# Down-projection weights loaded as four consecutive rows per partition, and the inner columns of the expert written in that order

## The chip, the cores and the metric

One core of one Trainium2 chip runs the whole program. The metric is the device time of one execution in microseconds, lower is better; the median of a few runs is compared.

## What is computed

One decoder layer for 288 tokens (256 of a prompt, 32 of 8 sample sequences): a token mixer with four gated-delta heads and four GLA heads, then a mixture of 32 experts of which each token uses four, then a final norm. All of it is in float32. The part that the change touches is one expert:

```python
def expert_block(args):
    xe, e = args
    gu = xe @ w_up[e] + b_up[e]                       # (rows, 2048)
    gate = jnp.minimum(gu[:, :D_FF], SWIGLU_LIMIT)    # 7.0
    up = jnp.clip(gu[:, D_FF:], -SWIGLU_LIMIT, SWIGLU_LIMIT)
    act = (up + 1.0) * gate * jax.nn.sigmoid(SWIGLU_ALPHA * gate)
    return act @ w_down[e] + b_down[e]                # w_down[e]: 1024 inner rows x 1024
```

The sum over the 1024 inner columns of `act` may be taken in any order, if `act` and the rows of `w_down` are ordered alike.

## The kernel before, in words

The program is written by hand, one instruction stream for each engine, with semaphores between them. The token mixer fills the first 340 us. Then comes the loop over 16 pairs of experts; an expert takes up to 64 token rows at a time (`CAP`), and with these inputs one round over all 32 experts is enough. The last part adds the last pair's rows and normalizes.

**Weights.** An expert's weights are 12 MB, in six units of 2 MB: four of `w_up` (u = 0 to 3) and two of `w_down` (u = 4 and 5). Each unit has its own slot of 16 KB per partition in the tile `ring`, and SyncE loads unit u of the next expert as soon as TensorE has read that slot for the last time for this one (`load_unit`, L311; the waits are on `w_used`, `p_up` and `p_yd`). So a load may take nearly the time of one expert until it is needed. `w_up` is already read as consecutive rows: partition p holds rows 8p to 8p+7, and a unit is 16 KB in a row for each partition. `w_down` is read with inner row 128k + p on partition p, four values of k in a unit, so that each partition gets four separate rows of 4 KB.

**One pair on TensorE.** `up(i, 0)` (L862 the bias, L876 the matmuls) writes 128x512 results into bank 0 (the gate half) and bank 1 (the up half); the 64 token rows stand on partitions 0 to 63 for the inner columns 0 to 511 and on partitions 64 to 127 for 512 to 1023. Then come three transposes of the gating matrix, the first two scatter matmuls of the pair before (L856), `act_t` (four 128x128 transposes of `gu[:, 1]`, recorded at L473, the line of the helper that transposes), the other four scatter matmuls, `down(i, 0)` (L862 and L896) and `up(i, 1)`. For the pair's second expert the order is: `gather(0)` (12 matmuls at L905 that select the next pair's token rows, from a tile that is read with a step of eight elements), `act_t`, `gather(1)`, `down(i, 1)`.

**One expert on VectorE.** `swiglu(i, q)`: when `up` is done, two clamps out of PSUM (L1355 to `gu[:, 0]`, L1356 to `gu[:, 1]`), a product (L1359), a second product with the sigmoid that ScalarE made of `gu[:, 0]` (L1362, the one that `act_t` waits for), then two small copies that pick bias rows (L1350, L1347). For the first expert of a pair `gain(i)` follows in VectorE's queue: six additions into the tokens (L1374), for each of which a scatter matmul of TensorE waits, since scatter has two banks to alternate between. Then the next pair's gating is built (L1381 to L1394).

`down` reads `aT[:, k, ...]`, the transposed activations of inner columns 128k to 128k+127 within each half, as the stationary operand, against `w[:, k, h, :]` of the slot.

Of the kernel before, what the change touches and what calls it, by code (L numbers as in the profile page):

```python
# [5 lines left out]
P = 128  # L6
F32 = mybir.dt.float32
I32 = mybir.dt.int32
ALU = mybir.AluOpType
# [27 lines left out]
def program(nc, a, o):  # L37
    ctx = ExitStack()
    with ctx:
# [3 lines left out]
        def sem(name):  # L43
            return ctx.enter_context(nc.semaphore(name))

        bank = [ctx.enter_context(nc.psum_tensor(f"bank{i}", [P, 512], F32)) for i in range(8)]

        def cut(base, at, *shape):

            n = 1  # L50
            for s in shape:
                n *= s
            v = base[:, at:at + n]
            if len(shape) == 2:
                v = v.rearrange("p (a b) -> p a b", a=shape[0])
            if len(shape) == 3:
                v = v.rearrange("p (a b c) -> p a b c", a=shape[0], b=shape[1])
            return v

        UNIT = 4096
        ring = sb("ring", [P, 6 * UNIT])
        slot = [ring[:, i * UNIT:(i + 1) * UNIT] for i in range(6)]
# [43 lines left out]
        gu = cut(xb, 2 * D, 2, 512)  # L107
# [97 lines left out]
        WSLOT = [3, 4, 2, 1, 5, 0]  # L205
# [16 lines left out]
        sems = {n: sem(n) for n in names}  # L222
# [22 lines left out]
        def bc(ap, *shape):  # L245
            return ap.broadcast_to(list(shape))

        def samples(ap):

            return ap.rearrange("p (b j) -> p b j", b=NB)  # L250

        @block.sync
        def _(sp):
# [13 lines left out]
            for u in range(7):  # L267
                if u >= 2:
                    sp.wait_ge(sems["p_proj"], 1 + 4 * (u - 1))
                dst = slot[1 + u % 2].rearrange("p (k n) -> p k n", k=KT)  # L270
# [14 lines left out]
            for u in range(2):  # L285
                sp.wait_ge(sems["p_proj"], (25, 29)[u])
                dst = slot[2 - u].rearrange("p (k n) -> p k n", k=KT)
# [10 lines left out]
            sp.dma_start(x2[0:SMP, 2, :], a["x_sample"].rearrange("b s d -> (b s) d")).then_inc(sems["x_again"], 16)  # L298

            up = a["w_up"][0].rearrange("e (p k) n -> e p (k n)", p=P)  # L300
            dn = a["w_down"][0].rearrange("e (k p) n -> e p k n", p=P)

            def load_unit(e, u):

                dst = slot[WSLOT[u]]
                if u < 4:
                    src = up[e, :, UNIT * u:UNIT * (u + 1)]
                else:
                    dst = dst.rearrange("p (k n) -> p k n", k=4)
                    src = dn[e, :, 4 * (u - 4):4 * (u - 4) + 4, :]  # L310
                sp.dma_start(dst, src).then_inc(sems[f"ld_w{u}"], 16)  # L311

            sp.wait_ge(sems["osq_ok"], 3)
            sp.wait_ge(sems["p_oT"], 1)
            load_unit(0, 0)
            load_unit(0, 1)
            sp.wait_ge(sems["p_proj"], 33)
            load_unit(0, 2)
            sp.wait_ge(sems["p_proj"], 37)  # L320
            load_unit(0, 3)
# [12 lines left out]
            with sp.Fori(1, rounds * E_N) as m:  # L334
                e = m % E_N
# [5 lines left out]
            for t in range(NTT):  # L341
                sp.wait_ge(sems["y_fin"], t + 1)
                dst = o[0][0, P * t:P * (t + 1), :] if t < 2 else o[1].rearrange("b s d -> (b s) d")
# [4 lines left out]
        def _(g):  # L348
# [34 lines left out]
            for u in range(3):  # L383

                g.wait_ge(sems["proj_ok"], 1 + 4 * (u + 1))
                d, raw = cs[:, 4 * u:4 * u + 4, :], raws[u % 2]
                g.tensor_copy(d[:, :, 0:3], raw[:, :, SEQ:SEQ + 3])
                for n in range(4):
                    r = samples(raw[:, n, HEAD + SEQ:RAW])
                    i = g.tensor_copy(samples(d[:, n, 3:27]), r[:, :, NS:NS + HEAD])  # L390
                c.done(i, "cs_ok")
# [557 lines left out]
        def _(v):  # L949
# [16 lines left out]
            for t in range(NTT):  # L966
                n = TN[t]
# [13 lines left out]
            def conv(u):  # L981
                v.wait_ge(sems["proj_ok"], 1 + 4 * (u + 1))
                old = cT[:, 4 * u:4 * u + 4, :]
                raw, ce = raws[u % 2], ces[u % 2]
                c.done(v.memset(raw[:, :, 0:HEAD], 0.0), "v_step")
                for n in range(4):
                    c.done(v.tensor_copy(samples(raw[:, n, HEAD + SEQ:RAW])[:, :, 0:HEAD], samples(old[:, n, :])), "v_step")
                for i in range(4):
                    for n in range(4):
                        w = vecT[:, 8 + 12 * i + 4 * u + n:9 + 12 * i + 4 * u + n]  # L990
                        if i == 0:
                            c.done(v.tensor_scalar(ce[:, n, 0:CW], raw[:, n, 0:CW], w, None, ALU.mult), "v_step")
                        else:
                            tap = v.scalar_tensor_tensor(out=ce[:, n, 0:CW], in0=raw[:, n, i:i + CW], scalar=w,
                                                         in1=ce[:, n, 0:CW], op0=ALU.mult, op1=ALU.add)
                            if i == 3 and n == 3:
                                c.done(tap, "conv_lin")
                            else:
                                c.done(tap, "v_step")
                v.wait_ge(sems["conv_sig"], u + 1)  # L1000
                e = raw[:, :, 0:CW]
                c.done(v.tensor_tensor(convT[:, :, 0:SEQ], ce[:, :, 0:SEQ], e[:, :, 0:SEQ], ALU.mult), "v_step")
                at = HEAD + SEQ
                for n in range(4):
                    r = lambda b: b[:, n, at:RAW].rearrange("p (b j) -> p b j", b=NB)[:, :, 0:NS]
                    i = v.tensor_tensor(convT[:, n, SEQ:T].rearrange("p (b j) -> p b j", b=NB), r(ce), r(raw), ALU.mult)
                c.done(i, "conv_ok")
# [49 lines left out]
            def hd(ap):  # L1057
                return ap.rearrange("p (a d) -> p a d", d=P)
# [17 lines left out]
            for t in range(NTT):  # L1076
                if t == 1:
                    g_diffs(2)
                n = TN[t]
                q, k, vv = (hd(qkv[0:n, t, QK * j:QK * (j + 1)]) for j in range(3))  # L1080
# [10 lines left out]
            for t in range(NTT):  # L1091
                n = TN[t]
                m = upi[:] if t < 2 else upis[:]
                c.done(v.tensor_tensor(Dtt[t], Dtt[t], bc(m.unsqueeze(1), n, H, n), ALU.mult), "d_ok")
            for t in range(NTT):
                n = TN[t]
# [7 lines left out]
            for t in range(NTT):  # L1104
                n = TN[t]
# [14 lines left out]
            for t in range(NTT):  # L1120
                n = TN[t]
                k = hd(qkv[0:n, t, QK:2 * QK])
# [36 lines left out]
            for k, (l, t) in enumerate(INV):  # L1159
                n = TN[t]  # L1160
# [143 lines left out]
            for t in range(NTT):  # L1304
                n = TN[t]
# [7 lines left out]
            for t in range(NTT):  # L1313
                n = TN[t]
# [25 lines left out]
            for t in range(NTT):  # L1340
                n = TN[t]
# [3 lines left out]
            def pick_gu(e):  # L1345

                v.tensor_copy(sel_gu, bc(ident[:, bass.ds(e * 4, 4)].unsqueeze(2), P, 4, CAP)).then_inc(sems["sel_ok"], 1)  # L1347

            def pick_dn(e):
                v.tensor_copy(sel_dn, bc(ident[:, bass.ds(e * 2, 2)].unsqueeze(2), P, 2, CAP)).then_inc(sems["sel_ok"], 1)  # L1350

            def swiglu(i, q):
                at = q + 1
                v.wait_ge(sems["p_up"], i * 2 + at)
                v.tensor_scalar(gu[:, 0], bank[0][:], 7.0, None, ALU.min).then_inc(sems["gu_ok"], 1)  # L1355
                v.tensor_scalar(gu[:, 1], bank[1][:], 7.0, -7.0, ALU.min, ALU.max).then_inc(sems["gu_cl"], 1)  # L1356
                v.wait_ge(sems["gu_ok"], i * 2 + at)
                v.wait_ge(sems["gu_cl"], i * 2 + at)
                v.scalar_tensor_tensor(out=gu[:, 1], in0=gu[:, 1], scalar=1.0, in1=gu[:, 0], op0=ALU.add, op1=ALU.mult).then_inc(sems["ta_ok"], 1)  # L1359
                v.wait_ge(sems["ta_ok"], i * 2 + at)  # L1360
                v.wait_ge(sems["sig_ok"], i * 2 + at)
                v.tensor_tensor(gu[:, 1], gu[:, 1], sg, ALU.mult).then_inc(sems["act_ok"], 1)  # L1362

                e = i % PAIRS * 2 + q
                pick_dn(e)
                pick_gu(e + 1 if q == 0 else (i + 1) % PAIRS * 2)
# [47 lines left out]
            with v.Fori(0, rounds * PAIRS) as i:  # L1414
                swiglu(i, 0)
                gain(i)

                v.wait_ge(sems["p_S"], i + 2)
                gates_of((i + 1) % PAIRS).then_inc(sems["pp_ok"], 1)
                token_rows(i * 2 + 3, i * 3 + 6)  # L1420
                swiglu(i, 1)
# [11 lines left out]
            for t in range(NTT):  # L1433
                n = TN[t]
# [230 lines left out]
```

## Time and profile before

| | before |
|---|---|
| median of 3 runs | 1429.75 us (1429.18 to 1437.18) |
| profiled execution, its span | 1429.6 us |
| TensorE busy | 1370.5 us, 96% |
| TensorE weight loads (beside the matmuls) | 727.7 us |
| VectorE busy | 380.7 us, 27% |
| ScalarE busy | 222.8 us |
| GpSimd busy | 72.7 us |
| SyncE's DMA queue, share of 16 engines' span | 75.1% |
| moved by DMA | 434.16 MB in 74982 packets |
| mean granted TensorE clock | 0.982 |

The engines are read together: a busy share says little by itself, and the wait that ends last before the bounding engine's next instruction says what a change is worth. In rows of grouped instructions a line reads: source line, engine, operation, tile written, tile read, shape, count, busy time and mean duration of one, idle time of the engine before them and what ended it.

### The profile page before, as it was taken

To read this page: it belongs to the slowest core of one execution; us is meant where nothing else is said; L and a number is where in the kernel's file an instruction comes from. 1 tells how busy PE (TensorE), PEld (TensorE's weight loads), DVE (VectorE), ACT (ScalarE), POOL (GpSimd) and SP (SyncE) were. 2 spreads that over 40 slices of the span, in tenths; PEclk is the share of its full clock that TensorE was granted. 3 is DMA by queue.
4 is the path that set the end of the run, shared out by engine and by line. 5 is a ranking of instruction groups with operands and counts; after the bars stand their busy time and mean duration, and the time that the engine had idled before them with its cause. 6 is when DMAs were issued, how large, how long until landed. Compare 5 with 4: busy or idle time off the path is not lost.

```text
span 1429.6 us, 16035 instructions
## 1 busy us (share of the span) xinstructions
PE 1370.5 (96%) x6413; PEld 727.7 (51%) x6413; DVE 380.7 (27%) x825; ACT 222.8 (16%) x458; POOL 72.7 (5%) x113
## 2 busy tenths in 40 slices
PE   5999999798999999999999999999999999999997
PEld 3768887576353534435353535353443535353534
DVE  2676753434202031220202020203122020202023
ACT  2143333211010101010101101010101010110101
POOL 5010021223000000000000000000000000000000
PEclk9999998798999999999999999999999999999999
DMA  9332011455889898989989898989898988989880
GB/s 247 119 118 64 1 60 59 170 183 178 359 360 407 358 407 359 410 355 389 358 357 407 355 409 357 407 359 409 357 408 359 389 358 356 404 358 409 358 339 34
DMA packets 74982, 434.16 MB, mean 304 GB/s; under 512 B 8126, under 2 KB 14346, under 8 KB 58572
## 3 DMA queue, kind: packets, MB, share of 16 engines
q1 hardware_dynamic: 73820, 430.11, 75.1%
q0 software_dynamic: 1136, 3.71, 1.0%
q8 instruction: 16, 0.26, 0.1%
q14 instruction: 10, 0.08, 0.0%
HBM read 428.91 MB, written 4.88 MB: 303 GB/s over the span
## 4 chain that ended last, share of the span: by engine, by line
PE 88%; DVE 8%; issue 1%; ACT 1%; POOL 1%; DMA 0%; DVEq 0%; SPq 0%; ACTq 0%; POOLq 0%
PE bank L876 31%; PE bank L896 15%; PE bank L905 14%; PE bank L862 6%; PE bank L856 5%; PE bank L525 3%; PE bank L617 3%; PE bank L807 2%; PE bank L473 2%; PE bank L637 1%; PE bank L674 1%; DVE xb L1359 1%; DVE xb L1355 1%; PE bank L683 1%; PE bank L604 1%
## 5 line engine op out<-in xcount | busy, mean ns | idle before, releaser
L876 PE MATMUL bank<-ring,xb 128*64 128x512 f32 x2048 | 444.9, 592 | 0.0
L876 PEld LDWEIGHTS bank<-ring,xb 128*64 128x64 f32 x2048 | 147.3, 137 | 292.2 <-issue 292.2
L1355 DVE TENSOR_SCALAR xb<-bank 128x512 f32<-128x512 f32 x32 | 22.1, 692 | 844.3 <-PE bank L876 844.3
L896 PE MATMUL bank<-ring,zg 128*64 128x512 f32 x1024 | 225.2, 592 | 0.0
L905 PEld LDWEIGHTS bank<-zg,ob 128*128 128x128 f32 x816 | 196.8, 334 | 13.3 <-issue 13.3
L905 PE MATMUL bank<-zg,ob 128*128 128x128 f32 x816 | 201.4, 404 | 0.0
L896 PEld LDWEIGHTS bank<-ring,zg 128*64 128x64 f32 x1024 | 73.6, 137 | 146.2 <-issue 146.2
L856 PE MATMUL bank<-xb,bT 128*128 128x512 f32 (+1 forms) x204 | 98.4, 611 | 5.8 <-DVE qkv L1374 4.5
L862 PE MATMUL bank<-hT 128*64 128x512 f32 x384 | 94.9, 601 | 0.8 <-ACT xb L1605 0.8
L1610 ACT ACTIVATE zg<-xb 128x512 f32<-128x512 f32 x32 | 20.1, 630 | 460.2 <-DVE xb L1355 460.2
L525 PE MATMUL bank<-hT,ring 128*128 128x288 f32 x320 | 81.0, 414 | 0.0
L1374 DVE TENSOR_TENSOR qkv<-qkv,bank 128x512 f32<-128x512 f32 (+1 forms) x102 | 68.2, 682 | 40.4 <-PE bank L856 40.4
L1618 ACT COPY xb<-bank 64x512 f32<-64x512 f32 x64 | 37.1, 579 | 236.2 <-PE bank L896 235.4
L525 PEld LDWEIGHTS bank<-hT,ring 128*128 128x128 f32 x320 | 61.3, 193 | 17.7 <-issue 0.8
L462 POOL TENSOR_TENSOR rst<-rst,mhalf 128x1 f32<-128x1 f32 x3 | 2.6, 883 | 1075.4 <-DVE rst L1425 1075.3
L856 PEld LDWEIGHTS bank<-xb,bT 128*128 128x128 f32 (+1 forms) x204 | 27.9, 161 | 52.9 <-DVE qkv L1374 36.6
L862 PEld LDWEIGHTS bank<-hT 128*64 128x64 f32 x384 | 24.6, 136 | 52.2 <-issue 50.3
L617 PE MATMUL bank<-hT,ring 128*128 128x288 f32 x128 | 42.9, 451 | 0.1
L473 PE MATMUL bank<-ident,xb 128*128 128x128 f32 x152 | 27.0, 299 | 13.6 <-DVE xb L1362 7.3
L1612 ACT COPY zg<-bank 128x512 f32<-128x512 f32 x32 | 18.7, 585 | 114.9 <-PE bank L473 114.9
L473 PEld LDWEIGHTS bank<-ident,xb 128*128 128x128 f32 x152 | 20.0, 163 | 30.1 <-DVE xb L1362 20.5
L807 PE MATMUL bank<-zg,ring 128*128 128x288 f32 x128 | 34.6, 429 | 0.5 <-DVE zg L1229 0.5
(344 smaller groups left out, 892.9 us busy)
## 6 DMA issues: line engine op xcount, KB each, us to landing
ring<-in_w_up SPq DMA_DIRECT2D x128, 2048.0 KB, 12.1
ring<-in_w_down SPq DMA_DIRECT2D x64, 2048.0 KB, 9.5
ring<-in_w_in SPq DMA_DIRECT2D x7, 2048.0 KB, 8.3
ring<-in_w_out SPq DMA_DIRECT2D x2, 2048.0 KB, 7.9
ring<-in_state_gdn SPq DMA_DIRECT2D x4, 512.0 KB, 9.9
out<-ring POOLq DMA_DIRECT2D x1, 2048.0 KB, 12.1
xb<-in_x_prompt SPq DMA_DIRECT2D x1, 1024.0 KB, 5.2
sls<-in_state_gla SPq DMA_DIRECT2D x4, 256.0 KB, 7.1
```

What stands on the lines that cost most here:

```text
L473: return pe.transpose(out, src, ident[0:n, 0:n])
L525: i = pe.matmul(bank[at % 4][:, 0:T], w[:, k, n * P:(n + 1) * P], hT[:, k, :], start=k == 0, stop=k == KT - 1)
L617: i = pe.matmul(bank[0][:, 0:T], w[:, k, n * P:(n + 1) * P], hT[:, k, :], start=k == 0, stop=k == KT - 1)
L807: i = pe.matmul(bank[at % 4][:, 0:T], w[:, k, n * P:(n + 1) * P], zg[:, k, :], start=k == 0, stop=k == KT - 1)
L856: pe.matmul(bank[banks[at]][0:TN[t], :], S[:, TO[t]:TO[t] + TN[t]], yr[:, 512 * j:512 * (j + 1)], start=True, stop=True).then_inc(sems["p_ ...
L862: pe.matmul(bank[b][CAP * h:CAP * (h + 1), :], row_of[:, h, :], bias, start=True, stop=False, skip_group_check=True)
L876: last = pe.matmul(bank[g][CAP * h:CAP * (h + 1), :], xeT[:, k, q * CAP:(q + 1) * CAP], w[:, kk, g, h, :], start=False, stop=k == KT - 1, ...
L896: last = pe.matmul(bank[3][CAP * h:CAP * (h + 1), :], aT[:, k, CAP * (u - 4):CAP * (u - 3)], w[:, k, h, :], start=False, stop=u == 5 and k ...
L905: last = pe.matmul(bank[4 + j][:, n * P:(n + 1) * P], lhs, G[:, t, :], start=t == 0, stop=t == NTT - 1)
L1355: v.tensor_scalar(gu[:, 0], bank[0][:], 7.0, None, ALU.min).then_inc(sems["gu_ok"], 1)
L1374: v.tensor_tensor(d, d, bank[banks[at]][0:TN[t], :], ALU.add).then_inc(sems["sc_ok"], 1)
L1618: act.copy(yr[CAP * q:CAP * (q + 1), 512 * h:512 * (h + 1)], bank[3][CAP * h:CAP * (h + 1), :]).then_inc(sems["yb_ok"], 1)
```

## The change

`load_unit` reads `w_down` with a view in which partition p of half h holds the four consecutive rows 512h + 4p to 512h + 4p + 3, one run of 16 KB in place of four of 4 KB. Chunk k of the slot then holds inner row 512h + 4p + k on partition p, where it held 512h + 128k + p. So that `aT` has the same order, the two clamps write inner column 4m + k of their half to place 128k + m of `gu`: they read the bank in its order and write with an innermost step of 128 elements (512 B), four steps, then the next m. All that follows reads `gu` and `sg` as before. No instruction is added, removed or moved on any engine.

```diff
+        def by_cols(ap):
+
+            return ap.rearrange("p (m k) -> p m k", k=4)
+
+        def by_rows(ap):
+
+            return ap.rearrange("p (k m) -> p m k", k=4)
+
...
-            dn = a["w_down"][0].rearrange("e (k p) n -> e p k n", p=P)
+            dn = a["w_down"][0].rearrange("e (h p k) n -> e h p (k n)", h=2, k=4)
 
             def load_unit(e, u):
 
-                dst = slot[WSLOT[u]]
-                if u < 4:
-                    src = up[e, :, UNIT * u:UNIT * (u + 1)]
-                else:
-                    dst = dst.rearrange("p (k n) -> p k n", k=4)
-                    src = dn[e, :, 4 * (u - 4):4 * (u - 4) + 4, :]
-                sp.dma_start(dst, src).then_inc(sems[f"ld_w{u}"], 16)
+                src = up[e, :, UNIT * u:UNIT * (u + 1)] if u < 4 else dn[e, u - 4]
+                sp.dma_start(slot[WSLOT[u]], src).then_inc(sems[f"ld_w{u}"], 16)
...
-                v.tensor_scalar(gu[:, 0], bank[0][:], 7.0, None, ALU.min).then_inc(sems["gu_ok"], 1)
-                v.tensor_scalar(gu[:, 1], bank[1][:], 7.0, -7.0, ALU.min, ALU.max).then_inc(sems["gu_cl"], 1)
+                v.tensor_scalar(by_rows(gu[:, 0]), by_cols(bank[0][:]), 7.0, None, ALU.min).then_inc(sems["gu_ok"], 1)
+                v.tensor_scalar(by_rows(gu[:, 1]), by_cols(bank[1][:]), 7.0, -7.0, ALU.min, ALU.max).then_inc(sems["gu_cl"], 1)
```

VectorE's order at the head of the loop over pairs, before the change (`xb` holds `gu`; `zg` holds the sigmoid, `hT` the bias pickers, `qkv` the tokens):

```order
L1355 TENSOR_SCALAR xb<-bank 128x512
L1356 TENSOR_SCALAR xb<-bank 128x512
L1359 SCALAR_TENSOR_TENSOR xb<-xb 128x512
L1362 TENSOR_TENSOR xb<-xb,zg 128x512
L1350 ISA
L1350 COPY hT<-ident 128x128
```

The same place of the change, where each line number is higher by three:

```order
L1358 TENSOR_SCALAR xb<-bank 128x128x4
L1359 TENSOR_SCALAR xb<-bank 128x128x4
L1362 SCALAR_TENSOR_TENSOR xb<-xb 128x512
L1365 TENSOR_TENSOR xb<-xb,zg 128x512
L1353 ISA
L1353 COPY hT<-ident 128x128
```

Nothing has moved; the two clamps have a form of 128 by four elements in place of 512 in a row, and what reads their result is as it was.

## Rows read from the trace of the kernel before

**Rows 1.** The page's span and the busy time of TensorE.

```profile
span 1429.6 us, 16035 instructions
...
PE 1370.5 (96%) x6413; PEld 727.7 (51%) x6413; DVE 380.7 (27%) x825; ACT 222.8 (16%) x458; POOL 72.7 (5%) x113
```

**Rows 2.** Busy time by stretches, here that of the loop; columns as headed.

```profile
core 0: us, PE busy (x) PEld busy (x) DVE busy (x) ACT busy (x) POOL busy (x), PEclk, DMA share, GB/s
...
376.00:1406.00 1030.00, 1018.97 (x4462) 463.63 (x4461) 178.01 (x421) 115.80 (x186) 0.00 (x0) 1.00 0.91 372
```

**Rows 3.** TensorE's waits, longest sum first: sum in us, times, longest.

```profile
PE bank L473 <- DMA vrow<-in_gla_norm_w: 7.8, 1, 7.8
PE bank L473 <- DVE xb L1362: 7.3, 16, 0.5
...
PE bank L856 <- DVE qkv L1374: 4.5, 16, 0.3
```

**Rows 4.** The last-ending chain around a pair's first expert: start, us, what.

```profile
700.14 0.69 DVE xb L1355
700.84 0.61 DVE xb L1356
...
701.54 0.70 DVE xb L1359
...
702.26 0.16 DVE xb L1362
...
703.01 0.29 DVE hT L1347
703.29 0.61 DVE qkv L1374
...
703.95 3.82 PE bank L856 x8
```

**Rows 5.** Timeline of the same pair's second expert: start, us, engine, line, operation.

```profile
731.02 5.97 PE L905 MATMUL bank<-zg,ob 128*128 128x128 f32 x24
...
733.25 0.69 DVE L1362 TENSOR_TENSOR xb<-xb,zg 128x512 f32<-128x512 f32 x1
...
736.83 0.60 PE L473 MATMUL bank<-ident,xb 128*128 128x128 f32 x4
```

**Rows 6.** Groups of VectorE's instructions by line and shape: busy us, mean ns.

```profile
L1355 DVE TENSOR_SCALAR xb<-bank 128x512 f32<-128x512 f32 x32 | 22.1, 692 | 844.3 <-PE bank L876 844.3
...
L987 DVE COPY ob<-cT 128x24 f32<-128x24 f32 x8 | 1.5, 184 | 0.3
...
L1006 DVE TENSOR_TENSOR convT<-ob 128x32 f32<-128x32 f32 x8 | 1.0, 188 | 0.1
```

**Rows 7.** VectorE's memsets by line: ns min/median/max, first and last start.

```profile
L954 DVE MEMSET ss<- x1: 78/78/78, 1.5 to 1.5; 128x24 f32 x1
...
L957 DVE MEMSET resets<- x1: 298/298/298, 1.9 to 1.9; 128x288 f32 x1
...
L960 DVE MEMSET resets<- x1: 65/65/65, 2.6 to 2.6; 128x8 f32 x1
```

**Rows 8.** The page's weight loads of 128x128, then two selects of GpSimd's timeline.

```profile
L905 PEld LDWEIGHTS bank<-zg,ob 128*128 128x128 f32 x816 | 196.8, 334 | 13.3 <-issue 13.3
...
L856 PEld LDWEIGHTS bank<-xb,bT 128*128 128x128 f32 (+1 forms) x204 | 27.9, 161 | 52.9 <-DVE qkv L1374 36.6
...
16.43 0.66 POOL L378 TENSOR_SCALAR_AFFINE_SELECT mu<-mu 128x64 int32<-128x64 int32 x1
...
30.49 0.24 POOL L378 TENSOR_SCALAR_AFFINE_SELECT ml<-ml 128x64 int32<-128x64 int32 x1
```

**Rows 9.** Time from issue to landing of the `w_down` loads, us.

```profile
DMA to landing us min/median/max: 7.7/9.5/18.1
```

**Rows 10.** SyncE's timeline at two `w_down` issues, then the chain at their use.

```profile
712.38 3.82 SPq L311 DMA_DIRECT2D ring<-in_w_down  x2
...
744.15 6.87 PE bank L896 x32
```

## The prediction, written before the changed kernel was run

> **What bounds the kernel now.** I read the busy times first. The profiled execution spans 1429.6 us, of which TensorE is busy 1370.5 [rows 1]. In the stretch of the loop over expert pairs, from 376 to 1406 us, it is busy 1018.97 of 1030 us at the full granted clock (1.00, the level of 2.4 GHz), while the DMA engines are 91% busy and move 372 GB/s [rows 2]. Both shares are high, and only one of them can set the time. The waits of TensorE decide which. In the whole answer the only DMA that TensorE ever waits for is a small load at the start, once; none of its rows names `ring`, where the expert weights land. What it waits for in the loop is VectorE: 16 times the last product of the activation (L1362), 0.5 us at most, and 16 times an addition into the tokens (L1374), 0.3 us at most [rows 3]. So the weights arrive early, TensorE is the bound, and VectorE holds it at one place in each pair.
>
> The chain that ended last shows that place. When the first expert's `up` matmuls end, the chain leaves TensorE and goes through VectorE: clamp, clamp, product, product, a small copy, the first addition, and back to TensorE's scatter matmul at 703.95, some 3.8 us after the first clamp began at 700.14 [rows 4]. TensorE has two scatter matmuls and the gating transposes to fill most of that, but whatever VectorE's part grows by, the scatter matmul at its end comes later by. That place is passed 16 times.
>
> For the second expert of a pair it is otherwise. The first half of `gather` keeps TensorE busy from 731.02, and the transposes that need the activation start only at 736.83, while L1362 started at 733.25 and took 0.69, so it was done at 733.94 [rows 5]. VectorE is 2.9 us early there.
>
> **The load.** Per unit, 512 runs of 4 KB become 128 runs of 16 KB. The bytes, the slots, the waits ahead of each issue and the order in SyncE's queue stay. Two issues follow each other within 3.82 us from 712.38, and the matmuls that read the first of the two units start at 744.15 [rows 10]. A landing takes 9.5 us in the median and 18.1 at the longest [rows 9]. Even the longest ends at 730.5, and leaves 744.15 - 712.38 - 18.1 = 13.7 us. A landing that gets quicker hands TensorE nothing, because TensorE doesn't wait for it; one that gets slower costs nothing until it is longer than 31.8 us. The next loads in SyncE's queue are issued when TensorE frees their slots, not when these land, so they don't move either. What hides this edit is that the unit is asked for one whole expert ahead. Priced: 0 us. Below nothing I exclude for the same reason, no wait is there to be shortened. DMA share and packet count should fall, the time should not.
>
> **The two clamps.** Each writes 512 elements per partition at one address after another in 0.692 us (32 of L1355) [rows 6]. Afterwards each element goes 512 B from the one before. The trace has no VectorE instruction that writes 512 elements so, hence bounds.
>
> From below: nothing. The source is read as before and no element is saved, so a gain has no cause. The rows nearest in kind speak for nothing too. L954 and L957 set 24 and 288 elements in a row in 78 and 298 ns, (298 - 78)/264 = 0.83 ns for each; by that line eight elements take 78 - 16 x 0.83 = 65 ns. L960 sets eight elements that are 16 B apart, and takes 65 ns [rows 7]. And L987 writes 24 elements in eight runs of three with 28 B from run to run, in 184 ns, where L1006 writes 32 in a row in 188 ns [rows 6]: the eight jumps leave no mark that can be seen. Both are small, and neither has a step of 512 B.
>
> From above: twice the time. The one place of this program where a wide operation walks SBUF with a large step is the gather: its weight load of 128 columns, read eight elements apart, takes 334 ns where the one of scatter, read in a row, takes 161 [rows 8]. That is a read, on another engine, but 173 ns more for 128 elements is 1.35 ns an element, and for 512 elements 0.69 us, so a clamp would take 1.38 us. Farther still stand two selects of GpSimd on 64 elements, 0.66 us where single elements alternate with gaps and 0.24 where they don't [rows 8]: 6.6 ns an element, 3.4 us for a clamp. It reads and writes with a step and tests each element by its place, and I take it for a property of that engine's select; I keep it out of the range and name what it would be: past the 2.9 us of the second expert it would cost (6.7 + 3.8) x 16 = 168 us.
>
> I take nothing for the extra cost. It is nearest to the two VectorE rows that write, and the source is a bank in float32, where the clamp already makes one element at a time: a copy with no special speed has none to lose.
>
> The Trainium skill has a rule against this change: the page "SBUF — State Buffer", section "Door 1: The DMA port swizzle (why `[64,N]` ≈ `[32,N]`)", says that SBUF is reached in lines of 16 bytes, that an access needs two hits on a line to hide the memory's latency, and that each access to a new line pays. By it every element of the new clamps would pay, and the weight loads of the gather agree with it; the memset L960, a new line for each element, does not. Its sum would be that of the first rival below. The page "VectorE: DVE Perf Modes", section "Mode 1× (REGULAR) — the baseline", says the opposite for this engine: the plain mode takes odd steps and PSUM operands at one result a cycle. Its sum is mine.
>
> **The sum.** Against the profiled execution's own 1429.6 us: load 0, first expert's clamps 2 x 0 x 16 = 0, second expert's 0 (hidden under `gather`, and with 2.9 us to spare). That gives 1429.6; the median of the runs stands 0.15 above the span, so 1429.7.
>
> **The rivals.**
> 1. *The write with a step costs as much again.* Slower. For the first expert both clamps stand one after the other on the chain, 2 x 0.69 = 1.38 us, and the product, the small copies, the first addition and with it the scatter matmul behind them all move by that. For the second expert 1.38 us is less than 2.9 and costs nothing. ScalarE's sigmoid starts after the first clamp and moves by 0.69 only, so it doesn't end last. 16 x 1.38 = 22.1 us: 1451.8 us, 1.5% slower. For it: the weight loads of rows 8. Against: rows 7 and the jumps of L987. It decides from 14.3/(16 x 2) = 0.45 us a clamp, where it passes 1%; with a partial price, say a quarter as much again (0.17 us), it is 5.5 us and 1435, inside 1%. Chance 0.22 for the doubling and its neighbourhood, 0.07 for a partial price.
> 2. *The long runs collide or arrive late.* The loop already uses 91% of the DMA engines. If runs of 16 KB made the units of `w_down`, or the `w_up` units behind them, land later than 31.8 us after the issue, TensorE would wait. For it only the high share; against it 13.7 us to spare in the worst landing of 64, and that `w_up` is loaded in runs of 16 KB already. If all landings took 15 us more than the longest, it would be 1.3 us in each of 32 experts, 42 us: 1471. Chance 0.03.
> 3. *The load was the bound after all*, and fewer runs speed the loop. All of TensorE's idle time in the loop is 1030 - 1019 = 11 us, and rows 3 give 7.3 + 4.5 of it to VectorE. So at most about 1 us could be won by loads: 1428.7, not a gain that can be told. A faster kernel would need VectorE's chain to be shorter. Chance of faster by over 1%: 0.02.
> 4. *The longer runs are cut up again* and nothing changes in the DMA rows. Then the time is still the forecast's; it is no case of its own for the time.
>
> **How the numbers follow.** The forecast (no price on either side) has 0.66, the partial price 0.07, the doubling 0.22, late loads 0.03, faster 0.02. About 1% is what a measurement of this kernel can tell from no change. Faster by over 1%: 0.02. Within 1%: 0.66 + 0.07 = 0.73. Slower by over 1%: 0.22 + 0.03 = 0.25. Without the doubling the range would hold 0.73, short of 8 in 10, so it reaches to 1452; below, 1427 covers the spread of the lower runs and the 1 us of rival 3. The likeliest case alone would be 1428 to 1431.
>
> **What would show each step.** Right: the clamps' groups (L1358 and L1359 now) still show about 692 and 681 ns each; TensorE's waits for the last product and the first addition still sum to 7.3 and 4.5 us; no wait of TensorE names `ring`; packets fall by 64 x (512 - 128) = 24576, to about 50400; the landing of `w_down` is at most a little shorter. Wrong in the first rival's way: clamps near 1.38 us, TensorE's waits at those two places longer by 1.4 us a pair, and the second expert's transposes still without a wait. Wrong in the second's: a DMA named as what ended a wait of TensorE at L876 or L896. What would make the prediction wrong is above all a price of 0.45 us or more on each clamp.

## The result, and the profile after

The changed kernel takes 1440.67 us in the median of 19 runs (1433.94 to 1448.72), the kernel before, on the same chips, 1430.36 us (1426.94 to 1437.96). The ratio is 1.0073, with a 95% interval of 1.0055 to 1.0090: slower by about 10.4 us. The forecast was 1429.7 us and no change. The kernel is slower instead, by more than the interval leaves to chance. The time lies in the stated range only because the range was stretched to 1452 for the doubled clamp; the forecast's own working did not lead there.

The page of the changed kernel, whose line numbers are higher by three, answers to [rows 1] and [rows 6]:

```profile
span 1437.7 us, 16035 instructions
...
PE 1367.9 (95%) x6413; PEld 726.0 (50%) x6413; DVE 402.2 (28%) x825; ACT 223.0 (16%) x458; POOL 72.9 (5%) x113
...
DMA packets 50407, 434.16 MB, mean 302 GB/s; under 512 B 8127, under 2 KB 14347, under 8 KB 25805
```

As many instructions as before, 24575 packets fewer, and 21.5 us more work on VectorE. Its groups by line and shape (busy us, mean ns of one) say where:

```profile
L1359 DVE TENSOR_SCALAR xb<-bank 128x512 f32<-128x512 f32 x32 | 34.0, 1063 | 0.0
L1358 DVE TENSOR_SCALAR xb<-bank 128x512 f32<-128x512 f32 x32 | 33.6, 1050 | 833.9 <-PE bank L879 833.9
...
L1362 DVE SCALAR_TENSOR_TENSOR xb<-xb 128x512 f32<-128x512 f32 x32 | 22.2, 692 | 3.3
```

The two clamps went from 692 and 681 ns to 1050 and 1063; the product behind them, whose tiles and steps did not change, still takes 692. Of TensorE's waits (sum in us, times, longest) one has grown against [rows 3]:

```profile
PE bank L476 <- DVE xb L1365: 17.7, 16, 1.1
...
PE bank L859 <- DVE qkv L1377: 4.5, 16, 0.3
```

The wait for the last product went from 7.3 to 17.7 us, by 10.4; that for the first addition stayed at 4.5, and the only DMA that TensorE waits for is still the one small load ahead of the loop. The chain of a pair's first expert (start, us, what) against [rows 4]:

```profile
634.17 1.04 DVE xb L1358
635.21 0.91 DVE xb L1359
...
636.21 0.70 DVE xb L1362
...
638.62 3.82 PE bank L859 x8
```

From the first clamp to the first scatter matmul behind it pass 4.45 us where it was 3.81: 0.64 more, and 16 x 0.64 = 10.2 us. The clamps' records grew by 0.36 and 0.38, 0.74 together; 0.1 of that does not show on the chain because the second clamp starts before the first one's record ends (0.89 us after its start now, 0.61 before).

One thing helps in all that follows. Executions differ by some microseconds in the part before the loop, though the program there is the same: in the rows below the loop starts between 363.5 and 375.1 us. The starts of the first and of the last first-clamp of the loop stand in one row of each trace, and their distance leaves that part out. Before, then after (min/median/max ns, first and last start):

```profile
L1355 DVE TENSOR_SCALAR xb<-bank x32: 691/692/692, 368.3 to 1394.9; 128x512 f32<-128x512 f32 x32
```

```profile
L1358 DVE TENSOR_SCALAR xb<-bank x32: 1032/1048/1064, 366.1 to 1403.1; 128x512 f32<-128x512 f32 x32
```

1026.6 and 1037.0 us. All 10.4 us of the result are in the loop. I call this distance the loop's length below; it holds all 16 passes of a pair's first expert.

### The profile page after: what moved, and what is told of

Same layout as the page of the kernel before. It is cut to its first block, busy times and chain, and to the rows that moved or that the text cites. A ratio compares the mean times of both kernels' runs of the same rounds, so it can differ in the third digit from the quotient of the medians.

```text
span 1437.7 us, 16035 instructions
## 1 busy us (share of the span) xinstructions
PE 1367.9 (95%) x6413; PEld 726.0 (50%) x6413; DVE 402.2 (28%) x825; ACT 223.0 (16%) x458; POOL 72.9 (5%) x113
## 4 chain that ended last, share of the span: by engine, by line
PE 88%; DVE 8%; issue 1%; ACT 1%; POOL 1%; DMA 0%; DVEq 0%; SPq 0%; ACTq 0%; POOLq 0%
PE bank L879 31%; PE bank L899 15%; PE bank L908 14%; PE bank L865 6%; PE bank L859 5%; PE bank L528 3%; PE bank L620 2%; PE bank L810 2%; PE bank L476 2%; DVE xb L1358 1%; DVE xb L1359 1%; PE bank L640 1%; PE bank L677 1%; DVE xb L1362 1%; PE bank L686 1%
## 5 line engine op out<-in xcount | busy, mean ns | idle before, releaser
L1358 DVE TENSOR_SCALAR xb<-bank 128x512 f32<-128x512 f32 x32 | 33.6, 1050 | 833.9 <-PE bank L879 833.9
L528 PEld LDWEIGHTS bank<-hT,ring 128*128 128x128 f32 x320 | 61.2, 193 | 17.7 <-issue 0.8
L476 PE MATMUL bank<-ident,xb 128*128 128x128 f32 x152 | 27.0, 299 | 23.7 <-DVE xb L1365 17.7
```

The costliest lines, as they stand in the source:

```text
L476: return pe.transpose(out, src, ident[0:n, 0:n])
L528: i = pe.matmul(bank[at % 4][:, 0:T], w[:, k, n * P:(n + 1) * P], hT[:, k, :], start=k == 0, stop=k == KT - 1)
L1358: v.tensor_scalar(by_rows(gu[:, 0]), by_cols(bank[0][:]), 7.0, None, ALU.min).then_inc(sems["gu_ok"], 1)
```

## The experiments

**Which half of the change costs.** Theory A: the write with a step. Rival B: the 16 KB runs have a share. Two kernels each keep one half. They leave out the matching order of columns and rows, so their sums pair wrong values; no instruction, size or wait differs from those of the halves they keep. The cut diff gives the lines that matter.

```diff
 # clamps alone: the clamps of the change, with the loads of before
-            dn = a["w_down"][0].rearrange("e (h p k) n -> e h p (k n)", h=2, k=4)
+            dn = a["w_down"][0].rearrange("e (k p) n -> e p k n", p=P)
...
 # load alone: the load of the change, with
-                v.tensor_scalar(by_rows(gu[:, 0]), by_cols(bank[0][:]), 7.0, None, ALU.min)
+                v.tensor_scalar(gu[:, 0], bank[0][:], 7.0, None, ALU.min)
```

(and the same for the second clamp.)

> The clamps of the change with the loads of before: inner columns and down rows no longer stand in one order, so the sum of products is of wrong pairs; all instructions, sizes and waits are those of the change. Theory A (the write with a step of 512 B is the whole cost): each clamp takes 1.05 to 1.06 us as in the changed kernel, the chain of a pair's first expert is 0.73 us longer, 16 x 0.73 = 11.7 us, ratio to before 1.007 to 1.008. Rival B (the 16 KB runs share the cost, by traffic into SBUF that slows VectorE's writes): clamps shorter than in the changed kernel, toward 0.69 us, ratio under 1.004.

> The loads of the change with the clamps of before (again the pairing of columns and rows is wrong, nothing is left out). Theory A: clamps at 0.692 and 0.681 us, ratio 1.000 within 0.001, landing of the down units about 9.0 us. Rival B: a ratio of 1.003 or more, or VectorE's instructions of 512 elements above 0.70 us.

The clamps alone: ratio 1.0068 (1.0044 to 1.0092), loop 1037.0 us, 10.4 more where 11.7 were expected, since that sum left out the overlap of the two clamps. The clamps are as in the change:

```profile
L1363 DVE TENSOR_SCALAR xb<-bank x32: 1032/1048/1064, 371.1 to 1408.1; 128x512 f32<-128x512 f32 x32
```

The load alone: ratio 0.9993 (0.9969 to 1.0016), loop 1026.6 us, clamps at 692:

```profile
L1358 DVE TENSOR_SCALAR xb<-bank x32: 691/692/692, 371.2 to 1397.8; 128x512 f32<-128x512 f32 x32
```

The two halves add up to the whole without a remainder: 10.4 and 0.0 us. Rival B falls, and with it the load as a cause. The load of `w_down` lands after 8.9 us in the median and 17.4 at the longest here, against 9.5 and 18.1 [rows 9], and nobody waits for it.

**Which expert of the pair pays.** The step in the clamps for one of the two experts only, with the loads of before (the order of that expert's columns does not match the rows of `w_down`; the second clamp has the same edit, and the second kernel has `q == 1`):

```diff
-                v.tensor_scalar(by_rows(gu[:, 0]), by_cols(bank[0][:]), 7.0, None, ALU.min)
+                v.tensor_scalar(*((by_rows(gu[:, 0]), by_cols(bank[0][:])) if q == 0 else (gu[:, 0], bank[0][:])), 7.0, None, ALU.min)
```

> Loads of before; the clamps write with the step for a pair's first expert only (order of columns wrong there). Theory A with the chain as it was read: the whole cost, 11.7 us, ratio 1.007 to 1.008. Rival C (the cost comes in half from each expert, the cover of gather being smaller than read): ratio about 1.004.

> Loads of before; the step for a pair's second expert only. Theory A: 0.73 us lies inside the 2.9 us that gather leaves, ratio 1.000 within 0.001, with 16 clamps of each line at 1.05 us in the trace. Rival C: ratio about 1.004.

First expert only: ratio 1.0064 (1.0043 to 1.0085), loop 1406.1 - 369.1 = 1037.0 us. Second only: 0.9976 (0.9954 to 0.9998), loop 1390.7 - 364.0 = 1026.7 us. TensorE's waits for the last product, first kernel and then second:

```profile
PE bank L481 <- DVE xb L1370: 17.6, 16, 1.1
```

```profile
PE bank L481 <- DVE xb L1370: 7.3, 16, 0.5
```

So the chain was read rightly: the whole cost comes through the first expert, and `gather` covers what the second expert's clamps grow by. The second kernel's ratio lies under 1 by a little more than its interval; its loop is as long as before's to 0.1 us, so the difference is not in the part that was changed.

**What the write costs, by itself.** Single instructions behind the last store of the kernel before, where no DMA runs and nothing else is busy: 25 kinds of VectorE instruction of 512 elements, each issued twice (21 are clamps, the others a product, a copy and two memsets), then a copy on ScalarE in six ways, twice each. The whole ran once; the two of a kind agree within 3 ns, except for the clamps from SBUF to SBUF, where they differ by up to 37. The tile `ring` is free there.

```diff
+            v.wait_ge(sems["st_out"], 48)
+            c.done(v.tensor_scalar(ring[:, 0:512], bank[0][:], 7.0, None, ALU.min), "v_step")
...
+            c.done(v.tensor_scalar(ring[:, 0:512].rearrange("p (k m) -> p m k", k=4)[:, 0:128, :], bank[0][:].rearrange("p (m k) -> p m k", k=4), 7.0, None, ALU.min), "v_step")
```

> The kernel before, with single instructions added behind its last store, when no DMA runs and the other engines are done: VectorE's clamp of 512 elements with 25 ways to read and write, twice each, then six copies on ScalarE. 
Rows of VectorE, in this order: written in a row; with steps of 8, 16, 32, 512 and 516 bytes; in runs of two elements:

```profile
L1440 DVE TENSOR_SCALAR ring<-bank x1: 691/691/691, 1429.1 to 1429.1; 128x512 f32<-128x512 f32 x1
...
L1442 DVE TENSOR_SCALAR ring<-bank x1: 691/691/691, 1430.5 to 1430.5; 128x512 f32<-128x512 f32 x1
...
L1444 DVE TENSOR_SCALAR ring<-bank x1: 1053/1053/1053, 1432.0 to 1432.0; 128x512 f32<-128x512 f32 x1
...
L1446 DVE TENSOR_SCALAR ring<-bank x1: 1072/1072/1072, 1434.2 to 1434.2; 128x512 f32<-128x512 f32 x1
...
L1454 DVE TENSOR_SCALAR ring<-bank x1: 1024/1024/1024, 1442.7 to 1442.7; 128x512 f32<-128x512 f32 x1
...
L1458 DVE TENSOR_SCALAR ring<-bank x1: 1025/1025/1025, 1446.9 to 1446.9; 128x512 f32<-128x512 f32 x1
...
L1464 DVE TENSOR_SCALAR ring<-bank x1: 691/691/691, 1453.3 to 1453.3; 128x512 f32<-128x512 f32 x1
```

Theory A1 holds: 8 bytes cost nothing (so the form with two nested steps isn't what costs), every step from 16 to 1024 bytes costs 0.32 to 0.38 us, whether a power of two or not, so A2 falls; and with no DMA in flight the step of 512 bytes takes 1.024 us where the loop shows 1.050 and 1.063, so A3 falls too, with 0.03 to 0.04 us left to whatever else runs in the loop. Two elements written side by side and then a jump cost nothing. This is the rule of 16-byte lines of the Trainium skill, "SBUF — State Buffer", section "Door 1: The DMA port swizzle (why `[64,N]` ≈ `[32,N]`)", with its two hits on a line. The rows agree with it for this write: 691 ns with two elements on a line, 1053 with one.

Other rows of the same kernel tell why the forecast missed it. A memset in a row, one with the step of 512 bytes, a clamp that reads the bank with a step of 512 bytes and writes in a row, and a clamp from SBUF to SBUF, in a row and with the write step:

```profile
L1482 DVE MEMSET ring<- x1: 485/485/485, 1466.5 to 1466.5; 128x512 f32 x1
...
L1484 DVE MEMSET ring<- x1: 485/485/485, 1468.1 to 1468.1; 128x512 f32 x1
...
L1470 DVE TENSOR_SCALAR ring<-bank x1: 691/691/691, 1457.6 to 1457.6; 128x512 f32<-128x512 f32 x1
...
L1472 DVE TENSOR_SCALAR ring<-ring x1: 428/428/428, 1459.1 to 1459.1; 128x512 f32<-128x512 f32 x1
...
L1474 DVE TENSOR_SCALAR ring<-ring x1: 680/680/680, 1460.0 to 1460.0; 128x512 f32<-128x512 f32 x1
```

A memset doesn't pay at all, and the forecast had taken a memset for the price of a clamp. A read from PSUM doesn't pay either. The clamp from SBUF to SBUF pays too, but less: 0.25 us on 0.43.

**How the price grows, and with what.** A second kernel of the same kind, with widths from 8 to 512 elements and other steps.

> As the first probe: single VectorE instructions behind the last store of the kernel before. Theory (a write in SBUF that leaves the 16-byte line pays about 0.69 ns, and two in a line don't): step of 12 bytes between row and 16-byte time or equal to it, 20 bytes 1.05 us; with 8, 16, 32, 64, 128 and 256 elements a price that grows by 0.7 ns an element. If a buffer takes up the first writes, few elements cost nothing and the price sets in later, which would be why small rows of the trace showed none. Reading PSUM with steps of 16 and 32 bytes: 0.691 us.

Eight elements in a row and with a step of 16 bytes; 64 likewise; then 512 with steps of 12 and 20 bytes; then a product of two SBUF operands in a row, and one whose first operand is read with a step of 16 bytes:

```profile
L1450 DVE TENSOR_SCALAR ring<-bank x1: 167/167/167, 1437.4 to 1437.4; 128x8 f32<-128x8 f32 x1
...
L1452 DVE TENSOR_SCALAR ring<-bank x1: 172/172/172, 1437.8 to 1437.8; 128x8 f32<-128x8 f32 x1
...
L1462 DVE TENSOR_SCALAR ring<-bank x1: 226/226/226, 1440.0 to 1440.0; 128x64 f32<-128x64 f32 x1
...
L1464 DVE TENSOR_SCALAR ring<-bank x1: 270/270/270, 1440.5 to 1440.5; 128x64 f32<-128x64 f32 x1
...
L1446 DVE TENSOR_SCALAR ring<-bank x1: 830/830/830, 1433.5 to 1433.5; 128x512 f32<-128x512 f32 x1
...
L1448 DVE TENSOR_SCALAR ring<-bank x1: 1067/1067/1067, 1435.2 to 1435.2; 128x512 f32<-128x512 f32 x1
...
L1478 DVE TENSOR_TENSOR ring<-ring x1: 692/692/692, 1445.7 to 1445.7; 128x512 f32<-128x512 f32 x1
...
L1482 DVE TENSOR_TENSOR ring<-ring x1: 1062/1062/1062, 1448.0 to 1448.0; 128x512 f32<-128x512 f32 x1
```

The price starts with the first elements (5 ns for 8, 44 for 64, 0.7 ns an element), so no buffer hides it in small instructions; the memset is exempt at 64 elements too (112 ns both ways). The product shows that a read from SBUF with the step pays as a write does, 1062 ns against 692.

The clamps out of the bank fit one account, whatever their width: an element costs 1.04 ns ((691 - 226)/448), a new line about 1.75 ns ((1053 - 270)/448 at the step of 16 bytes), and the larger sum decides. Four elements with a step of 12 bytes touch three lines: 3 x 1.75 - 4 x 1.04 = 1.09 ns for each four, 0.14 us in all, and the row shows 0.14 (830 against 692). Two elements on a line: 2.08 ns against 1.75, nothing. This account is worked out from these rows, not seen in any counter. It has two limits: steps from 64 to 1024 bytes take 1011 to 1037 ns, a little less than it gives, and the clamp from SBUF to SBUF with its 680 ns doesn't fit it.

**The same reordering at other places.** Three kernels with the loads of the change and columns and rows in matching order. The last product reorders once instead of both clamps (it writes to `gu[:, 0]`, and the transposes read that); the transposes read their source with the step; each clamp walks in the other order and puts the step on the bank's side. In the first two the clamps write in a row. One line of each edit is shown:

```diff
 # last product
-                v.tensor_tensor(gu[:, 1], gu[:, 1], sg, ALU.mult)
+                v.tensor_tensor(by_rows(gu[:, 0]), by_cols(gu[:, 1]), by_cols(sg), ALU.mult)
 # transposes
-                    last = turn(bank[2][:, j * P:(j + 1) * P], gu[:, 1, j * P:(j + 1) * P], P)
+                    last = turn(bank[2][:, j * P:(j + 1) * P], by_cols(gu[:, 1])[:, :, j], P)
 # read side, against the change
-                v.tensor_scalar(by_rows(gu[:, 0]), by_cols(bank[0][:]), 7.0, None, ALU.min)
+                v.tensor_scalar(gu[:, 0].rearrange("p (k m) -> p k m", k=4), bank[0][:].rearrange("p (m k) -> p k m", k=4), 7.0, None, ALU.min)
```

> Loads as in the change, clamps in a row; the reordering is made once, by the last product (read in a row, written with the step to the free half of gu), so the result is that of the reference. Theory A: one write of two pays, 0.36 less a little, so 16 x 0.33 = 5 us, ratio 1.0035. Rival (the two operands read from SBUF hide it, or make it dearer): 1.000 or 1.007.

> Loads as in the change, clamps and products in a row; the four transposes of each expert read their source with a step of four elements (16 bytes). The result is that of the reference. If the weight loads of these transposes pay as those of the gather do (334 ns in place of about 163), four of them cost up to 4 x 0.17 = 0.68 us in each of 32 experts, 22 us, ratio up to 1.015; if the other transposes' matmuls cover them, about 1.000 to 1.003.

> The change with its loads, but each clamp walks in the other order: it reads the bank with a step of four elements (16 bytes) and writes gu in a row; the same elements end in the same places. In the probe reads from PSUM with steps of 8 and 512 bytes took 0.691 us. Theory (only where the write goes matters): clamps at 0.69 us, first to last first-clamp start 1026.6 us as before, ratio 1.000 within 0.001. Rival (a step of 16 bytes in PSUM pays, as the rule of 8-byte lines for PSUM would have it for this engine too): clamps near 1.05 us and ratio 1.007.

The last product: ratio 1.0026 (1.0004 to 1.0049), loop 1397.0 - 366.3 = 1030.7 us, so 4.1 us, a little under the 5 expected. The product takes 1.051 us in its group; TensorE's wait for it rose by 5.5 us (7.3 to 12.8) and its wait for the first addition fell by 1.4 (4.5 to 3.1), which is the difference.

The transposes: ratio 1.0014 (0.9994 to 1.0034), loop 1390.8 - 363.8 = 1027.0 us, 0.4 more than before. The weight loads of that line, the helper's, went from 162 to 218 ns in the mean over 144, of which 128 are these transposes, but a weight load runs beside the matmul ahead of it, and TensorE's busy time in the loop rose by only 1.9 us (1014.8 to 1016.8). Its wait for the first addition fell by 1.5 of that (4.5 to 3.0), which leaves the 0.4. The feared 22 us did not come.

The read side: ratio 1.0001 (0.9981 to 1.0022), and the clamp's row is that of before, with a loop of 1026.6 us:

```profile
L1358 DVE TENSOR_SCALAR xb<-bank x32: 691/692/693, 375.1 to 1401.7; 128x512 f32<-128x512 f32 x32
```

That is the change without its cost; the gain that is left is none. It also closes the argument: same loads, same elements in the same places, same instruction, and only the order in which it walks differs.

**What the place is worth.** Since VectorE's chain is what TensorE waits for, two kernels shorten it, on the kernel before. In the first VectorE's two small copies come after the first two additions. In the second, besides, the picker of down's bias is made before the clamps, and TensorE issues the bias matmuls of the first expert's `down` ahead of the transposes that wait.

```diff
...
                 swiglu(i, 0)
-                gain(i)
+                gain(i, range(2))
+                picks(i, 0)
+                gain(i, range(2, 6))
 # second kernel, besides
+                v.wait_ge(sems["w_used"], i * 8 + 1)
+                pick_dn(i % PAIRS * 2)
                 swiglu(i, 0)
...
                 scatter(i, range(2))
+                pe.wait_ge(sems["sel_ok"], i * 4 + 2)
+                start(3, sel_dn, b_dn)
                 act_t(i * 2 + 1)
...
```

> The kernel before, but for a pair's first expert VectorE's two small copies (the bias pickers) come after the first two additions instead of ahead of them. If the chain of VectorE sets this place, the first scatter matmul behind the transposes starts when these end (703.67 in the trace of before) and not at 703.95: 0.28 x 16 = 4.5 us less, ratio 0.997. If something else ends last there: 1.000.

> The kernel before with VectorE's two bias pickers moved as in the run with later picks, and the two bias matmuls pairs of the first expert's down issued ahead of the activation's transposes, which wait for VectorE (the picker of down's bias is made before the clamps). TensorE's idle 0.45 us a pair there is filled: against the run with later picks 16 x 0.45 = 7.2 us less, in all about 12 us less than before, ratio 0.992. Rival: the transposes end later by what the bias matmuls take beyond the idle time and the scatter matmul is late by it, which gives back what was won: 0.997.

The first: ratio 0.9967 (0.9943 to 0.9990). The second: 0.9914 (0.9884 to 0.9945), median 1420.1 us, the fastest kernel of the study, faster than the kernel before and the changed one. Their loops, by a clamp's row each (in the first kernel that of the second clamp, which stands in the same two places of the loop):

```profile
L1356 DVE TENSOR_SCALAR xb<-bank x32: 680/681/683, 372.8 to 1394.0; 128x512 f32<-128x512 f32 x32
```

```profile
L1358 DVE TENSOR_SCALAR xb<-bank x32: 691/692/693, 363.5 to 1375.5; 128x512 f32<-128x512 f32 x32
```

1021.2 and 1012.0 us, 5.4 and 14.6 less than before, where 4.5 and about 12 were expected. In the first, TensorE's wait for the first addition (4.5 us) is gone and that for the product is still 7.3. In the second both are gone from the answer; the bias matmuls fill the gap:

```profile
691.24 1.98 PE L856 MATMUL bank<-xb,bT 128*128 128x512 f32 x4
693.15 1.08 PE L862 MATMUL bank<-hT 128*64 128x512 f32 x4
694.16 0.66 PE L473 MATMUL bank<-ident,xb 128*128 128x128 f32 x4
694.65 3.72 PE L856 MATMUL bank<-xb,bT 128*128 128x512 f32 x8
```

The two waits sum to 11.8 us. The other 2.8 us of the 14.6 are in TensorE's busy time, as the stretch between the two clamps shows, before and then in the second kernel (columns as in [rows 2]):

```profile
368.30:1394.90 1026.60, 1014.84 (x4433) 454.96 (x4432) 181.31 (x427) 115.31 (x185) 0.00 (x0) 1.00 0.92 376
```

```profile
363.50:1375.50 1012.00, 1012.00 (x4433) 452.64 (x4433) 182.65 (x426) 115.32 (x185) 0.00 (x0) 1.00 0.93 382
```

Before, TensorE is idle for 11.8 us, which is the two waits and nothing else; in the second kernel it is never idle, and its busy time is 2.8 us less. The eight scatter matmuls behind the transposes account for 1.6 of that (16 x 0.1, 3.72 us where it was 3.82); why they and the rest take less without a wait ahead of them is open.

## Why the prediction was wrong

- **TensorE is the bound and no load is waited for: right.** (Some of TensorE's waits do name `ring`, but as written by VectorE ahead of the loop; none names a DMA into it.) The load alone left the loop at 1026.6 us. 24575 packets went, as forecast (24576), and the time did not.
- **The place where VectorE sets the pace: right.** What the first expert's chain grows by goes to the end, a second expert's growth does not; the single-expert runs gave 10.4 and 0.1 us.
- **The price of a clamp: wrong**, and this is the step that failed: "I take nothing for the extra cost". It is 0.36 and 0.38 us. The bounds held it, in the middle: nothing below, 0.69 above. The choice between them went by the rows "nearest in kind", memsets and runs of three elements. The memset turned out to be exempt from the very thing in question (485 ns with and without the step), and runs of three have their two hits on a line for free, so L987 [rows 6] was a row of the free case: its eight runs touch 12 lines, 21 ns by the account above against 25 for its 24 elements. Neither bore on single elements. The row that did, the gather's weight loads [rows 8], was a read on another engine, and gave the right sign with twice the size. Part of that is a misreading: the 161 ns set against 334 are a mean over two shapes. The scatter's loads of 128x128 alone take 188 ns, which would have made the upper bound 0.58 us a clamp and not 0.69.
- **The sum.** With 0.74 us for a pair's first expert, 16 x 0.74 = 11.8 us, it would have been 1441.5; measured is 10.4 more than before, because 0.1 us of each 0.74 overlaps.
- **The doubling rival** named the right cause, place and sign, at 22.1 us where 10.4 came. The partial price, named beside it at 0.07 with a quarter as much again, was nearest in size. The chances gave both together 0.29 and the forecast 0.66.
- **Late loads and the load as the bound**: neither showed in any run.
- **The rule of 16-byte lines of the Trainium skill** ("SBUF — State Buffer", section "Door 1: The DMA port swizzle (why `[64,N]` ≈ `[32,N]`)") was put second to the sentence of the Trainium skill, "VectorE: DVE Perf Modes", section "Mode 1× (REGULAR) — the baseline", that odd steps work in the mode of one result a cycle. That sentence says that they work, and gives no price for them; the prediction read it as if they were free. The measurement decides for the line rule: 1.75 ns for each element written with the step of 16 bytes, against 1.04 in a row.

## What to carry to other kernels

When a reordering has to be done by an instruction that reads PSUM and writes SBUF, let it write in a row and put the step on the read: 0.69 us against 1.05 for 512 elements here. Before a layout change is priced, ask whether anybody waits for what it makes faster, and look for the row that shares the mechanism (single elements, each on another line, from an operand) and not the one that shares the engine. Where two engines meet once in a loop, what stands between them on the slower one's queue is worth moving even when it is only 0.3 us of small copies.

## What the runs showed of the hardware that was not expected

- VectorE's clamp out of PSUM pays for its writes to SBUF by the line of 16 bytes: nothing at steps of 8 bytes, 0.32 to 0.38 us for 512 elements at 16 to 1024 bytes, 0.14 at 12 bytes, nothing in runs of two or four. Its reads from SBUF pay too: a product with one operand at a step of 16 bytes takes 1062 ns against 692.
- Memsets with a step don't pay: 485 ns for 512 elements (512 bytes) and 112 for 64 (16 bytes), either way.
- Reads from PSUM with steps of 8, 16, 32 and 512 bytes don't pay on VectorE (691 ns), nor does 512 bytes on ScalarE (585 ns). ScalarE's writes with a step of 512 bytes pay more than VectorE's: 1024 ns where 585 is the time in a row. Its reads from SBUF with that step: 1068 against 617.
- A clamp from SBUF to SBUF takes 428 ns in a row and 680 to 717 with the write step, less than the 1024 of the one from PSUM. A source in SBUF is not enough for that: a product of two SBUF operands with the same write step takes 1034. Why the write is cheaper in the instruction that is also faster in a row is open.
